# Expert stage: full 128-row tiles plus one 32-row plain-float32 tile in every round, and a later split of the up weights

## The diff under test

An expert gets full tiles for its rows beyond 32 only: it has as many full tiles as steps 32, 160, 288, ... lie below its count, and the rows that are left over (up to 32) go to a small tile of 32 rows. Expert 0 keeps at least one full tile. Each round now does one full tile and one small tile (a "visit"), and the number of rounds is the number of full tiles, but at least 16. Visits beyond the 16 experts' own take 32 rows each of the expert whose full tile comes last; where they have room for them, that expert has one full tile less. The small tile is computed in plain float32 with the unsplit weights: its 32 rows are the stationary side, and four matmuls go to four groups of 32 output rows, each with a quarter of the columns. Every visit loads the three matrices of its expert. Buffers of the full tile no longer alternate; the gate weights are split behind the gate product, the up weights behind the up product. Zeros are written into the unused result rows before the expert stage.

```diff
-SLOT_TILES = 2 * TOK // P + NE + 2
+SMALL = 32
+FULL = (2 * TOK - NE * (SMALL + 1)) // P + NE
+VISITS = FULL + 3
+SMALLS = NE + P // SMALL + 2
+COLS = FULL + SMALLS
 ALPHA = 2.0 ** 0.25
 EPS = 1e-5
 NEG = -1e30
...
+        FILL = ((FULL - NE) * P + SMALLS * SMALL) // NT
...
+                if t < NT:
+                    sp.dma_start(dram["y"][NE * P + FILL * t:NE * P + FILL * (t + 1), :], a["k_zero"]).then_inc(s_fill.sem, s_fill.unit)
 
...
+        st.link(nc.vector.tensor_tensor(cmp[:, :, :], over(count[:, :], NT), under(steps_, NE), ALU.is_gt))
+        st.link(nc.vector.tensor_reduce(full[:, :], cmp[:, :, :], X, ALU.add))
+        st.link(nc.vector.tensor_scalar(full[:, 0:1], full[:, 0:1], 1.0, None, ALU.max))
+        st.after(nc.vector.tensor_reduce(tiles[:, :], full[:, :], X, ALU.add))
+        st.after(nc.vector.scalar_tensor_tensor(out=spill[:, :], in0=full[:, :], scalar=-float(P), in1=count[:, :], op0=ALU.mult, op1=ALU.add))
+        st.link(nc.vector.tensor_tensor(key[:, :], full[:, :], at["rank"], ALU.mult))
+        st.after(nc.vector.tensor_scalar(limit[:, :], tiles[:, :], float(SMALL), -float(SMALL * (NE + 1) + P - SMALL), ALU.mult, ALU.add))
+        st.link(nc.vector.tensor_tensor(key[:, :], key[:, :], numbers, ALU.add))
+        st.link(nc.vector.tensor_tensor(lower_key[:, :, :], under(key[:, :], NE), over(key[:, :], NE), ALU.is_lt))
...
+        st.link(nc.vector.tensor_scalar(slots_full[:, :], full[:, :], float(P), None, ALU.mult))
+        st.after(nc.vector.scalar_tensor_tensor(out=jump[:, :], in0=slots_full[:, :], scalar=-float(P // SMALL), in1=jump[:, :], op0=ALU.mult, op1=ALU.add))
+        st.link(nc.vector.tensor_tensor(beyond[:, :, :], slotE[:, :, :], over(slots_full[:, :], NTT), ALU.is_ge))
+        st.after(nc.vector.scalar_tensor_tensor(out=moved[:, :, :], in0=slotE[:, :, :], scalar=float(P // SMALL - 1), in1=over(jump[:, :], NTT), op0=ALU.mult, op1=ALU.add))
+        st.link(nc.vector.scalar_tensor_tensor(out=slotE[:, :, :], in0=over(start[:, :], NTT), scalar=float(P), in1=slotE[:, :, :], op0=ALU.mult, op1=ALU.add))
+        st.link(nc.vector.tensor_tensor(beyond[:, :, :], beyond[:, :, :], moved[:, :, :], ALU.mult))
+        st.link(nc.vector.tensor_tensor(slotE[:, :, :], slotE[:, :, :], beyond[:, :, :], ALU.add))
...
+    def visiting(v):
+
+        st = tl
+        st.eng = v
+        over = lambda x, n: x.unsqueeze(2).to_broadcast([P, x.shape[1], n])
+        under = lambda x, n: x.unsqueeze(1).to_broadcast([P, n, x.shape[1]])
+        st.link(nc.vector.tensor_scalar(no_full[:, :], full[:, :], 0.0, None, ALU.is_equal))
+        st.link(nc.vector.scalar_tensor_tensor(out=placed[:, :], in0=no_full[:, :], scalar=FAR, in1=start[:, :], op0=ALU.mult, op1=ALU.add))
+        st.link(nc.vector.tensor_tensor(begun[:, :, :], under(placed[:, :], VISITS), over(visits, NE), ALU.is_le))
+        st.link(nc.vector.tensor_reduce(nbegun[:, :], begun[:, :, :], X, ALU.add))
+        st.after(nc.vector.tensor_tensor(free[:, :], visits, nbegun[:, :], ALU.subtract))
+        st.link(nc.vector.tensor_scalar(turn_f[:, :], nbegun[:, :], -1.0, None, ALU.add))
+        st.after(nc.vector.tensor_copy(route["turn"][:, :], turn_f[0:1, :]))
+        st.link(nc.vector.tensor_tensor_scan(free_rank[:, :], one16[:, :], no_full[:, :], -1.0, ALU.mult, ALU.add))
+        st.link(nc.vector.tensor_tensor(ahead[:, :, :], under(free[:, :], NE), over(free_rank[:, :], VISITS), ALU.is_lt))
+        st.link(nc.vector.tensor_reduce(gap[:, :], ahead[:, :, :], X, ALU.add))
+        st.link(nc.vector.scalar_tensor_tensor(out=gap[:, :], in0=no_full[:, :], scalar=-FAR, in1=gap[:, :], op0=ALU.mult, op1=ALU.add))
+        st.link(nc.vector.scalar_tensor_tensor(out=placed[:, :], in0=gap[:, :], scalar=FAR, in1=placed[:, :], op0=ALU.add, op1=ALU.min))
+        st.link(nc.vector.tensor_tensor(at_visit[:, :, :], under(placed[:, :], VISITS), over(visits, NE), ALU.is_equal))
+        st.after(nc.vector.tensor_reduce(total[:, :], full[:, :], X, ALU.add))
+        st.link(nc.vector.tensor_tensor(named[:, :, :], at_visit[:, :, :], under(numbers, VISITS), ALU.mult))
+        st.after(nc.vector.tensor_scalar(total[:, :], total[:, :], float(NE), -1.0, ALU.max, ALU.add))
+        st.link(nc.vector.tensor_reduce(visit_f[:, :], named[:, :, :], X, ALU.add))
+        st.after(nc.vector.tensor_copy(route["last"][:, :], total[0:1, :]))
+        st.link(nc.vector.tensor_copy(route["second"][:, :], visit_f[0:1, 1:2]))
         v.sem_inc(s_ready.sem, s_ready.unit)
...
         psH = ps("e_psH", [P, KF, P])
         psY = ps("e_psY", [P, 2, 512])
+        psA = ps("e_psA", [P, 512])
+        psB = ps("e_psB", [P, 512])
+        small_gu, small_y = psA[:, 0:2 * P], psA[:, 2 * P:2 * P + QD]
+        small_h, small_x = psB[:, 0:P], psB[:, P:P + KD * SMALL].rearrange("p (k m) -> p k m", k=KD)
...
+        def each_round(eng, fn):
+
+            with eng.Fori(1, NE - 1) as t:
+                fn(t)
+            n = eng.value_load(route["last"][0:1, 0:1], min_val=NE - 1, max_val=FULL - 1)
+            for t0 in range(NE - 1, FULL - 1, GROUP):
+                with eng.If(n > t0):
+                    with eng.Fori(t0, t0 + GROUP) as t:
+                        with eng.If(t < n):
+                            fn(t)
+            return n
...
+            def load_gate_up(e, v):
+                for j, name in enumerate(("gate", "up")):
+                    sp.wait_ge(s_sg.sem, s_sg.at(v))
+                    sp.wait_ge(s_used[j].sem, s_used[j].at(v))
+                    sp.dma_start(ew["gu"][:, j, :, :], a[f"w_exp_{name}"][ds(e, 1), :, :].rearrange("o (k p) f -> p (o k) f", p=P)).then_inc(s_gu_w[j].sem, s_gu_w[j].unit)
+
+            def load_down(e, v):
+                sp.wait_ge(s_sd.sem, s_sd.at(v))
+                for s in s_used_d:
+                    sp.wait_ge(s.sem, s.at(v))
                 sp.dma_start(ew["down"][:, :, :], a["w_exp_down"][ds(e, 1), :, :].rearrange("o (k p) f -> p (o k) f", p=P)).then_inc(s_d_w.sem, s_d_w.unit)
 
+            def visit(v):
+                e = expert_at(sp, v)
+                load_gate_up(e, v)
+                load_down(e, v)
 
...
+            sp.wait_ge(s_all.sem, s_all.at(1))
+            with sp.Fori(2, NE) as v:
+                visit(v)
+            n = sp.value_load(route["last"][0:1, 0:1], min_val=NE - 1, max_val=FULL - 1)
+            for v0 in range(NE, FULL, GROUP):
+                with sp.If(n >= v0):
+                    with sp.Fori(v0, v0 + GROUP) as v:
+                        with sp.If(v <= n):
+                            visit(v)
...
+            def weights_and_rows(t):
+                when_new(act, t + 1, split, GATE)
+                if not isinstance(t, int):
+                    when_new(act, t + 1, split, UP)
+                small_tanh(t + 1)
+                hidden(t)
+                x_half(t + 1, 0)
+                x_small(t + 2)
+                if isinstance(t, int):
+                    when_new(act, t + 1, split, UP)
+                y_half(t, 0)
+                x_half(t + 1, 1)
+                small_hidden(t + 1)
+                y_half(t, 1)
+                when_new(act, t + 1, split_down)
+
+            def one_round(t):
+                gate_tanh(t)
+                weights_and_rows(t)
+                y_small(t + 1)
...
+            def one_round(t):
+                fetch(t + 2)
+                fetch_small(t + 3)
+                when_new(pool, t + 1, rest_down)
+                pool.sem_inc(s_used_d[1].sem, 1)
...
+            def turn_small(v):
+                pe.wait_ge(s_xs.sem, s_xs.at(v + 1))
+                need(pe, s_se, v)
+                pe.sem_inc(s_pass, 1)
+                for k in range(KD):
+                    last = nc.tensor.transpose(small_x[:, k, :], xs[:, k * P:(k + 1) * P], ident[0:SMALL, 0:SMALL])
+                last.then_inc(s_st.sem, s_st.unit)
 
...
+            def small_gate_up(v):
+                for s in s_gu_w:
+                    pe.wait_ge(s.sem, s.at(v + 1))
+                pe.wait_ge(s_se.sem, s_se.at(v + 1))
+                need(pe, s_sh, v)
+                need(pe, s_sy, v)
+                for k in range(KD):
+                    for j in range(QUAD):
+                        last = nc.tensor.matmul(small_gu[SMALL * j:SMALL * (j + 1), :], xsT[:, k, :], ew["gu"][:, :, k, j * P:(j + 1) * P],
+                                                start=(k == 0), stop=(k == KD - 1))
+                last.then_inc(s_sg.sem, s_sg.unit)
 
             def turn_hidden(t):
...
+            def small_down(v):
+                pe.wait_ge(s_she.sem, s_she.at(v + 1))
+                pe.wait_ge(s_d_w.sem, s_d_w.at(v + 1))
+                need(pe, s_sy, v)
+                for k in range(KF):
+                    for j in range(QUAD):
+                        last = nc.tensor.matmul(small_y[SMALL * j:SMALL * (j + 1), :], hsT[:, SMALL * k:SMALL * (k + 1)],
```

(184 more changed lines are left out.)

578 lines of the change are left out of this document (321 added, 257 removed).

## The computation

```python
g_logits = u @ w_router_group + b_router_group          # top 1 of 4 groups
e_logits = u @ w_router_expert[g] + b_router_expert[g]  # top 2 of 4 experts in it
...
hg = u @ w_exp_gate[e]                  # 1024 -> 512
hu = u @ w_exp_up[e]                    # 1024 -> 512
act = silu(hg) * hu * comb              # comb: the weight of the visit
out = out + act @ w_exp_down[e]         # 512 -> 1024
```

## Baseline

| | |
|---|---|
| profiled execution | 1308.41 us, span 1306.5 us |
| mean granted clock of TensorE | 0.954 |
| TensorE busy | 1193.3 us (91%) |
| VectorE busy | 698.8 us (53%) |
| ScalarE busy | 579.8 us (44%) |
| GpSimd busy | 206.9 us (16%) |
| DMA | 316.95 MB, mean 243 GB/s |
| routing starts, first gate product starts | at 700.84 and 733.10 us |

### Its profile

The page is one execution under the profiler, slowest core; times in us unless marked ns, Lnnn a source line. Parts: engine busy times, 40 slices in busy tenths (PEclk is TensorE's granted clock), DMA queues, the critical chain, the costliest instruction groups (busy, mean ns, idle before and its releaser), DMA issues. The chain is left out here.

```text
span 1306.5 us, 21284 instructions
## 1 busy us (share of the span) xinstructions
PE 1193.3 (91%) x6981; PEld 903.1 (69%) x6982; DVE 698.8 (53%) x1195; ACT 579.8 (44%) x861; POOL 206.9 (16%) x164
## 2 busy tenths in 40 slices
PE   5999899999799989879992699999999999999985
PEld 3799777877355668448771587777778877777751
DVE  3457534333466767555546775778522454375237
ACT  3665533111355654223234355777522454365226
POOL 0000000000000000002431122243220022213156
PEclk8999989999899999979996799999999999999997
DMA  9997921249869978974326695999551455697574
GB/s 334 369 331 266 342 96 67 75 151 319 319 223 361 317 248 287 297 264 127 130 98 219 240 349 193 384 383 390 203 211 48 155 208 202 238 334 267 223 264 169
DMA packets 102029, 316.95 MB, mean 243 GB/s; under 512 B 12845, under 2 KB 21533, under 8 KB 95290
## 3 DMA queue, kind: packets, MB, share of 16 engines
q1 hardware_dynamic: 85354, 274.25, 59.9%
q0 software_dynamic: 6432, 23.33, 4.9%
q10 hardware_dynamic: 10176, 18.49, 3.7%
HBM read 281.22 MB, written 101.93 MB: 293 GB/s over the span
## 5 line engine op out<-in xcount | busy, mean ns | idle before, releaser
L2639 POOL TENSOR_TENSOR e_downl<-e_wd,e_downh 128x1024 fp32r<-128x1024 f32 x30 | 78.2, 2627 | 147.5 <-ACT e_downh L2549 147.5
L2549 ACT CAST e_downh<-e_wd 128x1024 fp32r<-128x1024 f32 x64 | 62.4, 1048 | 74.0 <-DMA e_wd<-in_w_exp_down 74.0
L2742 PE MATMUL e_psY<-e_downh,e_hTh 128*128 128x512 f32 x208 | 88.0, 423 | 5.8 <-ACT e_y L2569 2.8
L2742 PE MATMUL e_psG<-e_gateh,e_xTh 128*128 128x512 f32 x216 | 87.8, 406 | 3.5 <-DVE e_gatel L2663 2.4
L579 PE MATMUL n_psA<-n_wh,u_h 128*128 128x512 f32 (+1 forms) x216 | 88.2, 408 | 0.4 <-DVE n_wl L843 0.4
L2742 PE MATMUL e_psG<-e_uph,e_xTh 128*128 128x512 f32 x216 | 87.7, 406 | 0.0
L2743 PE MATMUL e_psG<-e_gateh,e_xTl 128*128 128x512 f32 x216 | 86.5, 400 | 0.0
L2744 PE MATMUL e_psG<-e_gatel,e_xTh 128*128 128x512 f32 x216 | 86.2, 399 | 0.0
L581 PE MATMUL n_psA<-n_wh,u_l 128*128 128x512 f32 (+1 forms) x216 | 85.7, 397 | 0.0
L580 PE MATMUL n_psA<-n_wl,u_h 128*128 128x512 f32 (+1 forms) x216 | 85.4, 395 | 0.0
L2743 PE MATMUL e_psG<-e_uph,e_xTl 128*128 128x512 f32 x216 | 85.3, 395 | 0.0
(11 more groups left out here) (426 smaller groups left out, 2597.6 us busy)
## 6 DMA issues: line engine op xcount, KB each, us to landing
e_wg<-in_w_exp_gate SPq DMA_DIRECT2D x16, 2048.0 KB
e_wu<-in_w_exp_up SPq DMA_DIRECT2D x16, 2048.0 KB
e_wd<-in_w_exp_down SPq DMA_DIRECT2D x16, 2048.0 KB, 13.3
out_k_s<-in_cache_win_k SPq DMA_DIRECT2D x8, 4088.0 KB, 24.1
out_v_s<-in_cache_win_v SPq DMA_DIRECT2D x8, 4088.0 KB, 34.3
a_wring<-in_w_ada SPq DMA_DIRECT2D x16, 1024.0 KB, 5.2
scratch_y<-e_y ACTq DMA_DIRECT2D x54, 256.0 KB, 4.8
n_wr<-in_w_in SPq DMA_DIRECT2D x20, 512.0 KB, 10.8
```

The source lines that it names most:

```text
L2549: nc.scalar.copy(w["down"][H_][:, k, :], ew["down"][:, k, :]).then_inc(s_dh.sem, s_dh.unit)
L2639: nc.gpsimd.tensor_tensor(w["down"][L_][:, k, :], ew["down"][:, k, :], w["down"][H_][:, k, :], ALU.subtract).then_inc(s_dp.sem, s_dp.unit)
L2742: nc.tensor.matmul(dst, left[H_], right[H_], start=first, stop=False)
```

## Forecast, written ahead of the run

TensorE was taken to bound the expert stage: 19 rounds, 490 us, save 10 us; longer routing gives back about 9, the partly hidden first small visit returns about 4. Sum about 5 us faster: 1302 us, range 1262 to 1345.

## Timing with the edit

Faster: a run takes 1.1% less time than it did.

With the change the kernel takes 1292.41 us (median of 4 runs, 1288.03 to 1295.62), before it 1308.33 us (median of 3 fast runs; a fourth run, of 1889.1 us, was slow and is left out). It is 15.9 us faster; the ratio on record is 0.9893, 95% interval 0.9865 to 0.992. The forecast was 1302 us, about 6 us faster than before (its sum said 5), with a range from 1262 to 1345.

The account below looks back on a forecast made before the run.

Parts of the forecast that it names:

- The mechanism: Expert stage: TensorE is busy 98 to 99 of each 100 us, so a round costs what its matmuls cost; fewer, longer rounds.
- The price of a round: Expert stage: about 25.8 us a round with the change, against 18.5 us before.
- Break-even: Expert stage: 19.4 rounds with the change would cost as much as the 27 rounds before, about 500 us.
- The number of rounds: Expert stage: 27 rounds fall to 19, 490 us, 10 us less; one round more or less moves it by 26 us.
- The small products: Small tile's gate, up and down in each round: twelve groups of four float32 matmuls cost 6.0 us.
- The hand-offs: Each round: about 0.8 us new, since hidden rows are turned and used without up's product in between.
- The start: Before the expert stage: longer routing chain costs about 9 us; first small visit partly runs where TensorE waits, about 4 us back.
- The strongest rival: Expert stage: 20 or 21 rounds, or weights late as each visit reloads 6 MB; about 1335 us; slower given 0.38.

## Afterwards

### Why the forecast came out as it did

The mechanism held: TensorE paces the expert stage, and the change trades rounds for longer rounds. Before, 27 rounds of about 18.5 us (906 records in 200 us, 84 a round) filled the stage; after, 18 rounds, at 25.40 us each where nothing else waits. Nine full-tile rounds off are worth 9 x 18.5 = 167 us; 18 rounds that are 6.9 us longer put 124 us back. Of the 43 us left a gap of 13.0 us at the stage's end takes its part, and a start that is 14.2 us longer takes another: about 16 us by this sum, 15.9 measured. The price of a round is shown by a run as well: with one more round, and nothing else changed, the kernel took 1314.95 us instead of 1292.41.

That the direction came out right is in part luck. The forecast of a faster kernel was worked out for 19 rounds, and with 19 rounds the kernel is slower than before. It counted one round too many, and it put the start too low and the gap at the end at nothing; these errors have opposite signs. Break-even lies between 18 and 19 rounds, not at the 19.4 of the forecast.

**The number of rounds, 19 in the forecast, was 18.** One round less is 26 us in the sum; this term was mis-sized in the kernel's favour. The forecast let six or seven experts lose a tile, and the last expert one more. With the last expert's tiles all kept the kernel ran 19 rounds (152 gate matmuls at 8 a round), so eight tiles went because their rows fitted into a small tile, and one with the last expert. The reason given (many experts a little above a multiple of 128 rows) was only part of it. The weights are split for 10 experts instead of 16, so the other six have at most 32 rows and had cost a whole round of 18.5 us each; those six give most of the nine rounds. The profile before shows 27 rounds but not the counts; the range, 1262 to 1345 us, held about one and a half rounds either way.

**The price of a round, 25.8 us in the forecast, was 25.40 where nothing else waited.** (The fifteen rounds behind the first took 386.6 us, 786.84 to 1173.40, which is 25.8 each with their waits.) The small products were priced at 6.0 us from sets of four float32 matmuls elsewhere in the kernel before, at 0.5 us a set, and took 3.59 + 1.86 = 5.45 us. The hand-offs were put at 0.8 us; the wait ahead of down is 0.51 us. The Trainium skill, "TensorE: Matmul & The Clock Gate", Part 3 ("Packing small matmuls") and the table of goals in "Why this matters for your kernels", says that narrow matmuls whose outputs lie in different groups of 32 partitions run side by side. The trace agrees, by an estimate from its rows: a set leaves eight records of 256 columns and takes 0.45 us, which is 4.6 columns a nanosecond if each record is one pass, where the 48 full-width matmuls of gate and up, of 512 columns each, take 11.40 us (969.07 to 980.47), 2.2 columns a nanosecond.

**The start, 9 us longer in the forecast less 4 hidden, was 14.2 us longer.** From the first routing step to the first gate product it took 32.3 us before (700.84 to 733.10) and 46.4 after (704.52 to 750.96). The list of tokens comes 4.2 us later on its clock. The first rows then wait for VectorE to finish the list of visits. The first small product, 5.5 us long, stands ahead of the first gate and wasn't hidden at all. Its rows were ready at 745.22 us, just before that product began at 745.42. (The first round took 35.9 us, 10.5 over a steady one, and the granted clock was 0.83 from 760 to 780 us; the fifteen rounds behind it were 5.6 us over in all. The stage before had a like excess, 518.2 us against 27 x 18.5 = 500: 25 of its rounds took 470.1 us, 18.8 each, and the rest lies at its ends. So the two nearly cancel.)

**The end held a cost that the forecast lacked: 13.0 us without work.** The rounds beyond the fifteenth lie in three groups of four, since their number is known only at run time; with 18 rounds two groups are unused, and TensorE stands still while it passes over them. The gate and up of the last round then start at the lower clock level (a first matmul of 0.79 us instead of 0.50; the granted clock was 0.82 over the 14.6 us behind the gap) and lose about 2 us more. It was no wait for rows: those of that gate were ready at 1196.38 us, 2.5 us before the gap began. With the two unused groups left out the gap was 1.25 us and the kernel took 1275.53 us, 16.9 us less; with a loop of constant length it took 1277.22 us. In the gap the two instruction queues moved 7 packets, and none in the short gap; from 800 to 1180 us they moved 6 in all. The four other kernels that pass over the two groups fit: 12.0 us and 15.2 us with 7 packets (one more round; hidden rows ahead of the splits), 7.6 and 7.3 us with 3 and 2 packets where the small products, and with them the code passed over, were cut short. The Trainium skill, "Runtime: NRT & Kernel Launch", section "Instruction fetch mechanics", says that a taken branch to code outside the window that has been fetched must wait for a DMA of that code. The traces fit that; they do not show that it is the whole 13 us.

**The time in sum.** From the first gate product to the last stage's first matmul it took 518.2 us before (733.10 to 1251.32) and 487.4 us after (750.96 to 1238.34): 30.8 us less, where the forecast had 10. The step from one to the other: one round fewer is 26 us, 18 rounds at 0.4 us less are 7, and the gap with its slow clock gives 15 back, which makes 28; the excess of the rounds, 16.1 us after and 18.2 before, adds 2. The start took 14.2 us more, where the forecast had 5. Together that is 16.6 us; the medians differ by 15.9. (The two profiled executions differ by 12.8 us only, since routing began at 700.84 us before and at 704.52 after. In the six other kernels with the change ScalarE's first step of routing came at 697 to 701 us, against 700.80 before, so the 3.7 us are scatter, and the zeros written ahead of the stage cost nothing that can be seen.) The forecast of 1302 us was 10 us too high because the errors in the count and the price of the rounds (26 and 7 us) were larger than the end that it lacked (15 us) and the start that it put too low (9 us).

**The strongest rival, weights that come late, did not bind here but lies close.** The forecast named 20 or 21 rounds or late weights as the way to a slower kernel. With 19 rounds it was slower already, 1314.95 us, because the gap was not in my sum and the start too small in it. Late weights appeared only when I moved the splits behind the hidden rows: the buffers of the unsplit gate and up weights came free 12.1 and 18.9 us after the small product's start instead of 3.9 and 11.8, TensorE waited 29.8 us ahead of the small gate and up products, and the kernel took 1335.11 us.

**What the kernel would take without its small products stays open in part.** With seven eighths of the small gate and up product and three quarters of its down left out, the kernel took 1264.71 us, 27.7 us less, not the 77 to 85 that these products take on TensorE: the product is also the cover under which the next gate weights are split, and with it gone TensorE waited 33.6 us for the hidden rows at a lower clock. The rounds of that kernel tell the price where nothing waits: those that split no weights took 21.4 us at full clock, 4.0 us less than 25.40 with 4.5 us left out, and no load held them up. Those that split took 26.1 us. With the hidden rows put ahead of the splits the difference between whole and short products was 54.5 us (1335.11 - 1280.65), but TensorE waited there ahead of the small products in both, 29.8 and 37.8 us, by the times for the loads. Neither difference of times is the pure price.

### What to carry to other kernels

When work is cut into padded tiles, count the tiles by how full they are; here six experts had no more than 32 rows in their tile, and each cost as much as a full one. Price the loop's exit like a stage of its own: code for rounds that a given input doesn't use can cost, as here, 15 to 17 us, more than half a round, and that is not on any line of the kernel that does work. Before an operation is made shorter or an order is changed, look at what runs beneath it and what its last read sets free: a product that paces the round may hide a split, and a split that runs early may be what lets the next load start.

### What the runs showed of the hardware that was not expected

- Passing over two unused groups of code cost TensorE 11.8 us (13.0 with them, 1.25 without), and passing over two unused rounds inside a running group together with the group's exit only 1.25 us. Over the same two groups with 101 instead of 141 matmuls and transposes in each round the gap was 7.3 to 7.6 us.
- With short small products TensorE waited 2.11 and 0.62 us in a round that splits weights; behind the first of these waits the granted clock was 0.51 (950 to 955 us), the lower of its two levels, and the round took 26.1 us against 21.4 for one with the same work and waits of 0.21 and 0.51 us at full clock. So 2.0 us more of idle time cost 4.8 us.
